# Turning activations in 32x32 squares on VectorE, in another channel order, in place of TensorE products with the identity

## The edit

All turns but those of the queries and the pooled input leave TensorE. VectorE transposes each 128x512 result by squares of 32x32 within the quarters of the partitions, one instruction for a group, from SBUF to SBUF. Where L706 and L718 read the turned bank from PSUM and scaled it, a transpose now writes SBUF and the same product then scales it in place. The copies of ScalarE (L858, L903, L917) go. Since a quarter of the partitions holds another strip, the channels come out in another order; the rows of the weights that follow, and the per-channel columns, are put in that order (`turn`) before the launch. Shapes and sizes in the device's memory stay. The core of the diff:

```diff
+                def group(x, k0, g, n=16):
+                    return x[:, k0:k0 + n, TG * g:TG * g + TG]
+                def turned(dst, src):
+                    return nc.vector.transpose(dst, src.rearrange("p (b c) -> p b c", c=TG))
...
                 unit("gb", ...
-                    20: [turn(7, ya[:, 0, :], ya_turned, (ya_ready, 1))],
-                    22: [turn(6, ya[:, 1, :], ya_turned, (ya_ready, 2))],
-                    24: [turn(7, ya[:, 2, :], ya_turned, (ya_ready, 3), (yaT_ready, 1))]})
...
     (the same for yb, h, sg and sgc; hooks that stay drop the waits for a PSUM bank)
...
                     nc.vector.tensor_tensor(ya[:, g, :], ya[:, g, :], sga[:, g, :], ALU.mult).then_inc(ya_ready, 1)
+                for g in range(GROUPS):
+                    dve.wait_ge(ya_ready, g + 1)
+                    turned(group(yT, 0, g), ya[:, g, :]).then_inc(yaT_ready, 1)
...
-                for g, bank in enumerate((7, 6, 7)):
-                    dve.wait_ge(yb_turned, g + 1)
-                    nc.vector.tensor_tensor(by_strip(yT, 16, g), turned(bank), scaled("pscale", 0), ALU.mult)\
+                i = 0
+                for g in range(GROUPS):
+                    dve.wait_ge(yb_ready, g + 1)
+                    i = after(turned(group(yT, 16, g), yb[:, g, :]))
+                for g in range(GROUPS):
+                    dve.wait_ge(dve_step, i - GROUPS + 1 + g)
+                    nc.vector.tensor_tensor(group(yT, 16, g), group(yT, 16, g), blocks("pscale", 0, 16, TG), ALU.mult)\
                         .then_inc(ybT_ready, 1)
...
     (hidden_t(n) the same, with h, h1T and g1)
...
     glu(n): after the three products
+                    for g in range(GROUPS):
+                        dve.wait_ge(u_ready, GROUPS * n + g + 1)
+                        turned(group(uT[:, n, :, :], 0, g), sg[:, g, :]).then_inc(uT_ready, 1)
...
                     convolve(n)
+                def gate_t(n):
+                    for g in range(2):
+                        dve.wait_ge(gate_c, 2 * n + g + 1)
+                        turned(group(ycT, 16 * n, g), sgc[:, g, :]).then_inc(cT_ready, 1)
+                gate_t(0)
...
                 dve.wait_ge(ln_silu, 1)
                 for n in range(2):
+                    if n:
+                        gate_t(1)
                     dve.wait_ge(cT_ready, 2 * n + 2)
...
     scalar engine
-                            act.wait_ge(u_turned, GROUPS * n)
+                            act.wait_ge(uT_ready, GROUPS * n)
-                        act.wait_ge(c_turned, 2 * n)
+                        act.wait_ge(cT_ready, 2 * n)
...
     host
+    turn = np.arange(D).reshape(2, STRIPS, KB // 2, TG).swapaxes(1, 2).reshape(D)
+             "gate": units(w_c[turn, D:2 * D]), "gc": units(w_c[turn, 2 * D:]), "out1": units(a["w_out_c"][0][turn])}
```

More of the change, by code:

```diff
@@ L239, in build @@
         ya_ready = sem("ya_ready")
-        ya_turned = sem("ya_turned")
         yaT_ready = sem("yaT_ready")
@@ L245, in build @@
         yb_ready = sem("yb_ready")
-        yb_turned = sem("yb_turned")
         ybT_ready = sem("ybT_ready")
@@ L249, in build @@
         h_squared = sem("h_squared")
-        h_turned = sem("h_turned")
         h1T_ready = sem("h1T_ready")
@@ L257, in build @@
         u_ready = sem("glu_ready")
-        u_turned = sem("glu_turned")
         uT_ready = sem("glu_t_ready")
@@ L267, in build @@
         gate_c = sem("gate_c_ready")
-        c_turned = sem("gate_c_turned")
         cT_ready = sem("gate_c_t_ready")
@@ L494, in _ @@
                     5: [scores(4)], 8: [probs_turn(4)], 10: [weighted_values(4)],
-                    12: [scores(5)], 15: [probs_turn(5)], 17: [weighted_values(5)],
-                    20: [turn(7, ya[:, 0, :], ya_turned, (ya_ready, 1))],
-                    22: [turn(6, ya[:, 1, :], ya_turned, (ya_ready, 2))],
-                    24: [turn(7, ya[:, 2, :], ya_turned, (ya_ready, 3), (yaT_ready, 1))]})
+                    12: [scores(5)], 15: [probs_turn(5)], 17: [weighted_values(5)]})
                 unit("u", 0, 3, lambda kb, s, g: hp[:, s, kb, TG * g:TG * g + TG], every, free=((gate_a, 3),),
@@ L502, in _ @@
                      ready={0: (yaT_ready, 3), 16: (ybT_ready, 3)}, hooks={
-                    2: [turn(6, d[:, 0, :], d_turned, (d_copied, 1), (yaT_ready, 2))],
+                    2: [turn(6, d[:, 0, :], d_turned, (d_copied, 1))],
                     3: [turn(7, d[:, 1, :], d_turned, (d_copied, 2))],
                     5: [turn(6, d[:, 2, :], d_turned, (d_copied, 3), (dT_ready, 1))],
-                    8: [pool_products],
-                    10: [turn(7, yb[:, 0, :], yb_turned, (yb_ready, 1))],
@@ L508, in _ @@
[L508 to L513, removed]
+                    8: [pool_products]})
@@ L515, in h1 @@
+                unit("out0", 1, 3, lambda kb, s, g: yT[:, kb, TG * g:TG * g + TG], every, free=((yb_ready, 3),))
                 def h1(kb, s, g):
                     return h1T[:, kb, TG * g:TG * g + TG]
[L518 to L522, removed]
+                unit("val", 0, 0, h1, every, free=((h_ready, 3),), ready={0: (h1T_ready, 3), 16: (h1T_ready, 6)},
+                     hooks={12: [hidden_sums]})
@@ L523, in _ @@
                 unit("gate", 0, 3, h1, every, free=((h_ready, 6),))
[L524 to L527, removed]
+                unit("val", 1, 0, h1, every, free=((val_out, 3),))
                 unit("gate", 1, 3, h1, every, free=((sig_done, 3),))
[L529 to L532, removed]
+                unit("gc", 0, 0, h1, every[1:], free=((val_out, 6),))
@@ L533, in _ @@
                 unit("gc", 1, 3, h1, every[1:], free=((sig_done, 6),), hooks={
[L534 to L537, removed]
+                    9: [channel_sums(y, 7, ln_mean_mm, (conv_done, 2))],
@@ L539, in yc @@
+                    16: [channel_sums(sqc, 6, ln_var_mm, (ln_squared, 1), (rms1_out, 1))]})
                 def yc(kb, s, g):
@@ L542, in _ @@
                 unit("out1", 0, 0, yc, every[1:], free=((gate_c, 2),), onto=lambda g: h[:, g, 0, :],
-                     ready={0: (yc_ready, 1), 16: (yc_ready, 2)}, hooks={
-                    2: [turn(7, sgc[:, 0, :], c_turned, (gate_c, 3), (centred, 1))],
-                    3: [turn(6, sgc[:, 1, :], c_turned, (gate_c, 4), (var_ready, 3))]})
+                     ready={0: (yc_ready, 1), 16: (yc_ready, 2)})
                 def first_sums():
                     pe.wait_ge(h2_squared, 2)
-                    pe.wait_ge(cT_ready, 3)
+                    pe.wait_ge(centred, 1)
                     nc.tensor.matmul(ps[:, 7, 0:2], mat("same"), ss2[:, 0, :], start=True, stop=False)
@@ L713, in hidden, with hidden_t @@
                             .then_inc(h_ready, 1)
[L715 to L719, removed]
+                def hidden_t(n):
+                    i = 0
+                    for g in range(GROUPS):
+                        dve.wait_ge(h_ready, GROUPS * n + g + 1)
+                        i = after(turned(group(h1T, 16 * n, g), h[:, g, n, :]))
+                    for g in range(GROUPS):
+                        dve.wait_ge(dve_step, i - GROUPS + 1 + g)
+                        nc.vector.tensor_tensor(group(h1T, 16 * n, g), group(h1T, 16 * n, g),
+                                                blocks("g1", 16 * n, 16, TG), ALU.mult).then_inc(h1T_ready, 1)
                 dve.wait_ge(h_in, 16)
                 hidden(0)
-                hidden_t(0, 6, 7, 6)
+                hidden_t(0)
                 hidden(1)
-                hidden_t(1, 7, 6, 7)
+                hidden_t(1)
                 dve.wait_ge(rms1_mm, 1)
@@ L855, in _ @@
                     probs_t(r)
-                for g, bank in enumerate((7, 6, 7)):
-                    act.wait_ge(ya_turned, g + 1)
-                    nc.scalar.activation(by_strip(yT, 0, g), turned(bank), ACT.Copy).then_inc(yaT_ready, 1)
                 act.wait_ge(chunks_used, end("gb", 0))
@@ L898, in gate @@
                             .then_inc(sig_done, 1)
[L900 to L904, removed]
                 def gate_silu(n):
@@ L912, in gate_silu @@
                             .then_inc(gate_c, 1)
[L914 to L917, removed]
                 value(0)
                 gate(0)
-                glu_t(0, 7, 6, 7)
                 value(1)
                 gate(1)
-                glu_t(1, 6, 7, 6)
                 gate_silu(0)
-                gate_t(0, 7, 6)
                 act.wait_ge(centred, 1)
@@ L932, in _ @@
                 gate_silu(1)
-                gate_t(1, 7, 6)
                 for n in range(2):
@@ L989 @@
     parts = {"q": units(w_ab[:, 0:2048]), "kv": kv, "ga": units(w_ab[:, 2560:4608]), "u": units(w_ab[:, 4608:6656]),
-             "gb": units(w_ab[:, 6656:8704]), "pool": pool, "out0": units(a["w_out_ab"][0]), "val": units(w_c[:, 0:D]),
-             "gate": units(w_c[:, D:2 * D]), "gc": units(w_c[:, 2 * D:]), "out1": units(a["w_out_c"][0])}
```

(8 more changed lines are left out.)

5 lines of the change are left out of this document (removed).

## The computation

```python
# layer 0
z = rms_norm(h, norm_g[0]) @ w_in_ab
q, k, v, gate_a, u_b, gate_b = split(z)
y_a = window_attention(q, k, v, rel_bias, attn_sinks) * silu(gate_a)     # 2048 channels
y_b = multiscale_pool(u_b, w_pool, pool_scale) * silu(gate_b)            # 2048 channels
h = h + concatenate([y_a, y_b]) @ w_out_ab
# layer 1
z = rms_norm(h, norm_g[1]) @ w_in_c
val, glu_gate, gate_c = split(z)                                         # 4096 channels each
u = val * sigmoid(glu_gate)
y = causal_depthwise_conv31(u, dw_w) + dw_b
y_c = silu(layer_norm_over_channels(y) * ln_g + ln_b) * silu(gate_c)
h = h + y_c @ w_out_c
return rms_norm(h, final_norm_g)[:, 16:]
```

## Baseline

| | |
|---|---|
| median of three runs | 1260.21 us (1258.83 to 1261.4) |
| the profiled execution | 1260.04 us |
| its span, slowest core (core 0) | 1258.2 us |
| TensorE busy | 1184.2 us (94%) |
| VectorE busy | 280.3 us (22%) |
| ScalarE busy | 83.2 us (7%) |
| read from HBM | 491.66 MB, mean 392 GB/s over the span |

### One profiled run, no edit

The page is one execution under the profiler, slowest core; times in us unless marked ns, Lnnn a source line. Parts: engine busy times, 40 slices in busy tenths (PEclk is TensorE's granted clock), DMA queues, the critical chain, the costliest instruction groups (busy, mean ns, idle before and its releaser), DMA issues.

```text
span 1258.2 us, 22841 instructions; the slowest of 8 cores (1210.5 to 1258.2 us)
## 1 busy us (share of the span) xinstructions
PE 1184.2 (94%) x10998; PEld 403.7 (32%) x10998; DVE 280.3 (22%) x269; ACT 83.2 (7%) x164; POOL 11.6 (1%) x10
## 2 busy tenths in 40 slices
PE   6999999999999999999999999999999789977875
PEld 2455534334333333333333333333333125221211
DVE  3320064443000010000100000597005962100000
ACT  1000011121000000000100000000001001100000
POOL 0012000000000000000000000000000000000000
PEclk9999999999999999999999999999999999999999
DMA  8998799988999999999999999999999999999996
GB/s 363 430 427 338 283 360 353 351 326 343 377 388 418 408 425 397 406 384 409 400 388 401 407 411 405 390 403 401 415 409 420 427 427 428 426 429 427 428 426 259
DMA packets 36093, 494.19 MB, mean 393 GB/s; under 512 B 4128, under 2 KB 4256, under 8 KB 5920
## 3 DMA queue, kind: packets, MB, share of 16 engines
q1 hardware_dynamic: 34848, 486.29, 94.7%
q10 hardware_dynamic: 1152, 6.43, 1.2%
HBM read 491.66 MB, written 1.05 MB: 392 GB/s over the span
## 4 chain that ended last, share of the span: by engine, by line
PE 82%; DMA 17%; ACT 1%; SPq 0%; issue 0%; DVE 0%; ACTq 0%
PE ps L344 72%; DMA raw<-w_stream 17%; PE ps L388 2%; PE ps L475 1%; PE ps L405 1%; PE ps L392 1%; PE ps L390 1%; PE ps L458 1%; PE ps L420 0%; PE ps L337 0%; PE ps L372 0%; PE ps L430 0%; PE ps L445 0%; PE ps L446 0%; PE ps L431 0%; ACT attn L831 0%
## 5 line engine op out<-in xcount | busy, mean ns | idle before, releaser
L344 PE MATMUL ps<-raw,own 128*32 128x512 f32 x5632 | 615.7, 593 | 17.0 <-DMA raw<-w_stream 17.0
L344 PEld LDWEIGHTS ps<-raw,own 128*32 128x32 f32 x5632 | 182.8, 110 | 421.5 <-issue 393.4
L344 PE MATMUL ps<-raw,attn 128*32 128x512 f32 x2560 | 283.7, 594 | 34.8 <-DMA raw<-w_stream 34.8
L344 PE MATMUL ps<-raw,work 128*32 128x512 f32 x1536 | 170.4, 602 | 11.9 <-DMA raw<-w_stream 11.9
L344 PEld LDWEIGHTS ps<-raw,attn 128*32 128x32 f32 x2560 | 79.1, 110 | 229.8 <-issue 170.8
L344 PEld LDWEIGHTS ps<-raw,work 128*32 128x32 f32 x1536 | 49.7, 111 | 126.9 <-issue 114.1
L745 DVE TENSOR_TENSOR work<-attn,cols 128x3968 f32<-128x3968 f32 x16 | 68.7, 4292 | 31.3 <-ACT attn L903 30.8
L748 DVE TENSOR_REDUCE attn<-work 128x128 f32<-128x3968 f32 x16 | 68.6, 4286 | 0.5
L736 DVE TENSOR_TENSOR work<-work 128x512 f32<-128x512 f32 x6 | 3.8, 688 | 207.6 <-ACT work L897 207.6
L703 DVE TENSOR_TENSOR attn<-ps,attn 128x512 f32<-128x512 f32 x3 | 1.9, 685 | 153.9 <-PE ps L458 153.9
L784 DVE TENSOR_TENSOR work<-ps,work 128x512 f32<-128x512 f32 x4 | 2.7, 691 | 145.6 <-ACT work L942 145.5
(11 more groups left out here) (116 smaller groups left out, 326.9 us busy)
## 6 DMA issues: line engine op xcount, KB each, us to landing
raw<-w_stream SPq DMA_DIRECT2D x228, 2048.0 KB, 10.0
raw<-w_stream SPq DMA_DIRECT2D x4, 1024.0 KB, 14.8
work<-x_t SPq DMA_DIRECT2D x8, 416.0 KB, 17.1
attn<-bias_in ACTq DMA_DIRECT2D x1, 2496.0 KB, 22.3
work<-rows_in ACTq DMA_DIRECT2D x1, 1536.0 KB, 13.4
cols<-cols_in ACTq DMA_DIRECT2D x1, 1076.0 KB, 11.9
work<-gf_in ACTq DMA_DIRECT2D x1, 512.0 KB, 19.1
out_t<-work SPq DMA_DIRECT2D x2, 256.0 KB, 2.5
```

Source lines behind the costliest of these rows:

```text
L344: mm = nc.tensor.matmul(ps[TG * s:TG * s + TG, bank + i, :], stationary(j, s, g), raw[:, c % RING, STRIP * s:STRIP * s + STRIP], start=j = ...
```

## On the chip

Change in run time: -0.92%.

The changed kernel takes 1249.05 us (median of 4 runs, 1247.94 to 1249.92) against 1260.81 us of the kernel before in the same comparison: a ratio of 0.9908, 95% interval 0.9891 to 0.9926. The forecast was 1249.1 us. The slowest core differs between the two profiled executions (core 0 before, core 6 after), so single times of the two are good to a microsecond or so. One run each of two kernels further down (1275.18 us of the changed kernel, 1275.81 of the one with fourfold transposes), in which one core was slower at a lower granted clock, is left out. Over the four working cores the spans fell by 12.9, 10.1, 10.8 and 9.6 us, 10.85 on average; 10.95 was forecast.

The account below looks back on a forecast made before the run. TensorE was taken as the bound to about the end of gate 1, the weight stream after it; 1260.04 us less 15 turns x 0.73 = 10.95 gives 1249.1 us, own range 1247.8 to 1250.6, with rivals 1246.6 to 1251.6.

Parts of the forecast that it names:

- Two regimes: TensorE bounds up to about the end of gate 1 (945 us); the weight stream bounds gc and out1.
- 0.73 us for a turn, 10.95 for fifteen: Each turn costs TensorE 0.59 + 0.14 us; fifteen removed in gb, out0 and val save 10.95 us.
- the 0.59: Time of a turn in TensorE's chain, 0.59 us, taken for all four of its overlapping transposes.
- The turns of `gc` 0 are worth nothing: Three turns removed in gc 0 gain nothing, the weight queue being behind already; at most 2.2 us.
- Transposes at 0.7 us, hidden below 5.5: VectorE's 22 transposes take 0.7 us each, 15 us in all, and delay nothing unless one exceeds 5.5 us.
- the two thresholds: TensorE waits above 5.5 us a transpose at out0 0, j = 16, and above 5.9 us at the channel sums.
- The slower rival: VectorE's transposes come late at out0 0, j = 16: 3 us per us above 5.5, 1268.6 us at 12; chance 0.03.
- the wait at `gc` 1: TensorE's channel sums there wait for the convolution only if one transpose exceeds 5.9 us.
- all 18 count: All 18 turns ahead of 957 us, gc 0's three included, save 13.1 us, giving 1246.9 us; chance 0.05.
- only the 0.59 counts: Fifteen turns ahead of 945 us save 0.59 us each, 8.9 in all, giving 1251.2 us; chance 0.05.
- the sum of durations: 60 transposes ahead of 945 us save 0.286 us each, 17.2 in all, giving 1242.9 us; chance 0.01.
- the transfers bind the first part: Transfers at 402 GB/s limit the part before gate 1's end: 1254.5 us (0.04) or no change (0.02); chance 0.06.

Follow-up runs that it names:

- the one with fourfold transposes: Changed kernel with each of VectorE's 22 transposes done four times, each after the one before has ended; 1249.29 us, 0.9916 of the kernel before, when timed more closely.
- 15 put back: Changed kernel with 15 unused turns (four identity transposes each) back on TensorE in gb, out0, val 0 and val 1; 1259.37 us, 0.9994 of the kernel before.
- 7 put back: Changed kernel with 7 unused turns back on TensorE in gc 0 (3), gc 1 (2) and out1 0 (2); 1249.16 us, 0.9910 of the kernel before.
- the second time: The unaltered changed kernel timed once more, as base of the follow-up kernels; 1249.62 us, 0.9916 of the kernel before.
- the 14-fold run: Changed kernel with each of VectorE's transposes done 14 times; 1286.54 us, 1.0215 of the kernel before.

## Review

### Why the prediction was right

- *Two regimes.* Right: a turn costs its price ahead of the end of `gate` 1 (15 put back: 9.8 to 10.3 us by the medians, 10.86 in the trace) and nothing behind it (7 put back: 0).
- *The time, 1249.1 us for 1249.05.* That it agrees to 0.05 us is luck. The sum started from 1260.04; in the comparison the kernel before had 1260.81, so the medians are 11.8 us apart, and 10.8 the second time (1260.39 and 1249.62). The gain in the trace, 10.9, is what the sum foretold.
- *0.73 us for a turn, 10.95 for fifteen.* Right for turns that stand alone: 10.9 us at the end of `gate` 1, 10.85 over the cores. But the 0.59 is not the price of the four transposes: 0.435 is, and 0.30 of the 0.73 goes with the interruption.
- *The turns of `gc` 0 are worth nothing.* Right, as 7 turns put back show.
- *Transposes at 0.7 us, hidden below 5.5.* 0.68; four times as much is still hidden, and 14 times waits 14.1 and 13.1 us, where the two thresholds give 14.4 and 13.2. VectorE became 12.4 us busier, not 15: three in a row overlap, the scaled products now also stand three in a row, and one from SBUF takes 672 ns for 691 from PSUM.
- *The slower rival's price* was too low. It counted 3 us for each us above 5.5 and nothing for the wait at `gc` 1, for which the prediction had only the threshold (the expectation of the 14-fold run called it harmless). At 10.3 us for one that makes 1249.1 + 14.4 = 1263.5 us; 1286.54 was measured. A wait also costs the clock afterwards, and a long one the ring.
- *The rest of what the profile would show:* 24 instructions of L400, TensorE busy 1169.4 us (about 1168 forecast), waits for weights 67.4 (69), end of `gate` 1 at 934.32 (934.3), first transfer in the chain at 954.91 (955).
- *The other rivals.* That all 18 count falls with the seven turns put back; that only the 0.59 counts, with the 10.86 us of the trace; the sum of durations (17.2 us) with the result. That the transfers bind the first part falls too: beside three-group chunks they ran at 424 to 427 GB/s once `gc` 0 asked for it, above the 402 they showed before.

### What to carry to other kernels

Split the chain of waits by what ends the waits before pricing anything: the same instruction was worth 0.73 us in one stretch and nothing in another. Price an instruction of a pipelined engine from the chain with what comes after it, and then ask whether it is the work or the interruption that costs: small jobs between matmuls are cheaper in one place than scattered. When work leaves the bounding engine, look at what it frees (here two PSUM banks) and whether stages bound by different things can now be woven into each other.

### What the runs showed of the hardware that was not expected

- Twelve 128x128 float32 transposes in a row took TensorE 1.46 us between chunks, four took 0.59: about 0.11 us each once under way.
- A wait of TensorE of 2.7 us, behind pauses of 1.25 us, was followed by 64 short products in 12.82 us instead of 7.29, at a granted clock of 0.63 over that stretch; a wait of 13.1 us by 13.92 us, at 0.50. The Trainium skill, "TensorE: Matmul & The Clock Gate", Why this matters for your kernels, warns that a gap between bursts of matmuls brings the clock down. The wait of 13.1 us agrees; that of 2.7 us is shorter than the gaps it warns of, and the clock fell there too.
- VectorE's float32 transpose of 128x512 by squares takes 680 to 684 ns, no longer than a product of the same size (687 ns), and 0.74 us from one to the next when each waits for the one before (31.0 us for 42).
